# Layer 1's way from the output projection into the experts: a router in four column strips, x2 turned tile by tile, the first weight splits moved forward, the first gather evicted by halves

## The chip, the cores and the metric

One core of one Trainium2 chip runs the whole program. The metric is the device time of one execution in microseconds (us). The core's engines are TensorE (PE in the rows, PEld for its weight loads), VectorE (DVE), ScalarE (ACT), GpSimd (POOL) and SyncE (SP), which here only issues DMAs. The engines run their own instruction streams and meet at semaphores.

## The reference, cut to what matters

A two-layer backbone over 256 latent tokens and 256 context tokens, width 1024, float32. The part that concerns us is the end of layer 1, for the latent tokens alone:

```
h   = h + g1 * (concat(rmsnorm(y_conv), rmsnorm(y_attn)) @ w_out)      # output projection
xn2 = rmsnorm(h, norm2_g) * (1 + sc2) + sh2                            # "x2" in the kernel
logits = xn2 @ router                                                  # 256 x 8
top_v, top_i = top_k(logits, 2);  gates = softmax(top_v)
for e in range(8):                                                     # experts, D_FF_EXPERT = 1408
    out += combine[:, e] * ((silu(xn2 @ w1[e]) * (xn2 @ w3[e])) @ w2[e])
h   = h + g2 * out
```

## The kernel before

Activations are kept with the 1024 channels on the partitions, as KT = 8 tiles of 128 channels by tokens. A float32 product is made of three matmuls (lines 300, 301, 302): both operands are split into a high part, a rounded copy made by ScalarE, and a low part, the difference made by VectorE. Each weight chunk therefore passes DMA (SyncE's queue), ScalarE (line 267 or 1106), VectorE (line 273 or 1113) and then TensorE.

**Output projection of layer 1** (OUT_CH = 4 chunks of 256 columns). After chunk j TensorE increments `gemm_done`; VectorE adds two tiles of h (line 1771, `h_mixed1`); ScalarE squares them (line 489); TensorE sums the squares with a matrix of ones (line 528). At the end ScalarE takes the root (line 509), VectorE inverts it (line 534), and the eight tiles of x2 are made in turn: VectorE multiplies (line 549), ScalarE adds the shift (line 521). Beside that TensorE transposes h (line 948) for the later residual, ScalarE copies it into `htok` (line 960), VectorE writes eight diagonal tiles holding g2 (line 1777) and TensorE spreads them over the partitions with ones (line 953) into PSUM banks 4 and 5.

**Router** (`route_pe`, `route_act`, `route_dve`). When all of x2 is there, TensorE makes the logits with x2 as the stationary operand: for each 128-token block b and tile k a matmul of 128x128 weights against 8 moving columns (line 922; 16 products, 32 instructions). Then it transposes x2 (line 929) into banks 0 to 3; ScalarE copies each block to `x2t_h` (line 966), VectorE makes `x2t_l` (line 1011). VectorE runs a chain of small dependent steps (lines 985 to 1007) from the logits to `selected`; TensorE ranks the tokens within each expert by five small products (lines 935 to 939); VectorE turns ranks into positions (line 1014) and writes `pick_r`, the 0/1 matrix that picks the tokens of two experts (line 1352).

**Gather.** TensorE multiplies `x2t_h` and `x2t_l` by `pick_r` (line 1125, 32 matmuls of 256 columns for a pair of experts) into banks 0 to 3. ScalarE copies the whole (128x2048) to `xg_h` (line 1340), VectorE makes `xg_l` (line 1345), and TensorE waits for `xg_l` before the first expert.

**Experts.** The weights come in chunks through a ring of MRING = 6 slots (`mraw`, and `mwl` in the same place) with three places for the high part (`mwh`). For an up chunk (w1 and w3 of one k tile, 128x2816, 1.4 MB, two DMAs by line 1074) TensorE runs 18 matmuls; gate products go to banks 0 to 2 and the others to banks 3 to 5. SyncE loads chunk c when chunk c-6 is done (`mgemm`), except for the first six: chunks 0 to 2 are loaded behind the last w_out load, 3 to 5 after the last product of the output projection. ScalarE splits chunk c+2 when chunk c-1 is done. Before the change the split of expert chunk 0 stands behind the x2 tiles on ScalarE, and at the head of `route_dve` on VectorE; that of chunk 1 stands behind the router's steps.

Every engine's order is written out by hand; nothing is planned at run time. A second pass through the experts exists for the case that one expert gets more than 128 tokens; it isn't taken with this input.

Of the kernel before, what the change touches and what calls it, by code (L numbers as in the profile page):

```python
# [70 lines left out]
C_ALL = C_EPS + 1  # L71


def constant_table(np):
# [10 lines left out]
    for p in range(P):  # L85

        if p % 32 < 16:
            t[p + 16, C_ROT + p] = -1.0
        else:
            t[p - 16, C_ROT + p] = 1.0  # L90
        for g in range(2):

            t[HD * g + p % HD, C_DUP + (2 * g + p // HD) * P + p] = 1.0
        t[HD * (p // HD):HD * (p // HD + 1), C_BONES + p] = 1.0
        t[p, C_ID + p] = 1.0
        t[p, C_TRI + p + 1:C_TRI + P] = 1.0
    t[:, C_ONES:C_ONES + P] = 1.0
# [22 lines left out]
def hybrid_backbone(nc, x, c, ctx, c_ctx, w_ada, b_ada, norm1_g, norm2_g, w_in, conv_w, q_norm_g, k_norm_g,  # L120
# [5 lines left out]
    with ExitStack() as stack:  # L126
# [54 lines left out]
        wl, o = at("wl", o, [P, 2, SLOT], F32R)  # L181
        ada, o = at("ada", o, [P, 2, D])
# [524 lines left out]
        def att_act(act, layer):  # L707
            us = units(layer)
            for u in range(len(us) + AFTER):
                if u < len(us):  # L710
# [3 lines left out]
                    act.wait_ge(sem(f"negm{layer}"), u + 1)  # L714
                    if u >= 2:
# [5 lines left out]
                                   scale=-1.0).then_inc(sem(f"es{layer}"), 1)  # L721
                if 1 <= u < len(us) + 1 and u % 2:
                    pt_copy(act, layer, u - 1, lambda o, i: act.activation(o, i, ACT.Copy))
                if 2 <= u < len(us) + 2:
# [3 lines left out]
                    act.wait_ge(sem(f"rden{layer}"), v + 1)  # L728
# [4 lines left out]
        def att_dve(dve, layer):  # L733
            us = units(layer)
            for u in range(len(us) + AFTER):
                if u < len(us):
# [4 lines left out]
                        sem(f"mx{layer}"), 1)  # L741
                    dve.wait_ge(sem(f"mx{layer}"), u + 1)
                    i = layer * HEADS + hd
                    dve.tensor_scalar(negm[:, u:u + 1], mx[:, u:u + 1], -SCALE, nsink[:, i:i + 1], ALU.mult,
                                      ALU.min).then_inc(sem(f"negm{layer}"), 1)
                if 1 <= u < len(us) + 1:
                    v = u - 1
                    dve.wait_ge(sem(f"es{layer}"), v + 1)
                    dve.tensor_tensor(rden[:, v:v + 1], rsum[:, v:v + 1], esink[:, v:v + 1], ALU.add).then_inc(
                        sem(f"den{layer}"), 1)  # L750
                    if v % 2:
                        pt_copy(dve, layer, v, dve.tensor_copy)
                    dve.wait_ge(sem(f"den{layer}"), v + 1)
                    dve.reciprocal(rden[:, v:v + 1], rden[:, v:v + 1]).then_inc(sem(f"rden{layer}"), 1)
# [163 lines left out]
        def route_pe(pe):  # L918
            pe.wait_ge(sem("xh"), 7 * KT)
            for b in range(2):  # L920
                for k in range(KT):
                    last = pe.matmul(ps[:, 6, b * EXPERTS:(b + 1) * EXPERTS], x2[:, k, b * P:(b + 1) * P],
                                     router[:, k, :], start=k == 0, stop=k == KT - 1)
            last.then_inc(sem("logits"), 1)
            pe.wait_ge(sem("htok"), 2)
            for b in range(2):
                for k in range(KT):
                    a = (k % 4) * P
                    last = pe.transpose(ps[:, 2 * b + k // 4, a:a + P], x2[:, k, b * P:(b + 1) * P], ident)
                last.then_inc(sem("x2t_ps"), 1)  # L930
# [10 lines left out]
            pe.wait_ge(sem("x2t_l"), 2)  # L941
# [21 lines left out]
        def route_act(act):  # L963
            for b in range(2):
                act.wait_ge(sem("x2t_ps"), b + 1)
                act.activation(x2t_h[:, b, :], ps[:, 2 * b:2 * b + 2, :].rearrange("p a b -> p (a b)"),
                               ACT.Copy).then_inc(sem("x2t_h"), 1)
            act.wait_ge(sem("top"), 1)
# [3 lines left out]
            act.wait_ge(sem("g2_ps"), 1)  # L972
            act.activation(g2b[:, :], ps[:, 4:6, :].rearrange("p a b -> p (a b)"), ACT.Copy).then_inc(sem("g2b"), 1)
# [3 lines left out]
        def route_dve(dve):  # L977
# [5 lines left out]
            m_lo(dve, 0, 0, 0, 0)  # L983
            dve.wait_ge(sem("logits"), 1)
            link(dve.tensor_copy(route[:, R_LG, :, :].rearrange("p b e -> p (b e)"), ps[:, 6, 0:2 * EXPERTS]))
# [23 lines left out]
            for b in range(2):  # L1009
                dve.wait_ge(sem("x2t_h"), b + 1)  # L1010
                dve.tensor_tensor(x2t_l[:, b, :], ps[:, 2 * b:2 * b + 2, :].rearrange("p a b -> p (a b)"),
                                  x2t_h[:, b, :], ALU.subtract).then_inc(sem("x2t_l"), 1)
# [102 lines left out]

        def pairs(q):
            return EXPERTS // 2 * q

        def gather(pe, q, nth):
            pe.wait_ge(sem("pick"), pairs(q) + nth + 1)  # L1120
            for m in range(KT):
                o = ps[:, m // 2, (m % 2) * 2 * P:(m % 2 + 1) * 2 * P]
                for b in range(2):
                    for i, part in enumerate((x2t_h, x2t_l)):
                        last = pe.matmul(o, part[:, b, m * P:(m + 1) * P],  # L1125
                                         pick_r[:, b, :, :].rearrange("p x s -> p (x s)"), start=b == 0 and i == 0,
                                         stop=b == 1 and i == 1)
            last.then_inc(sem("xg_ps"), 1)

        def up_chunk(pe, q, e, kind, k, odd):  # L1130
# [752 lines left out]
```

## Time and profile before

| | us |
|---|---|
| median of 3 runs | 1339.59 |
| range | 1337.99 to 1341.67 |
| the profiled execution's own time | 1339.04 |
| its span, first to last instruction | 1337.3 |
| PE busy | 1227.3 (92%) |
| DVE busy | 919.3 (69%) |
| ACT busy | 599.9 (45%) |
| mean granted TensorE clock, of 2.4 GHz | 0.963 |

The profile is of one execution. Times in its rows are us from the start of the span. The granted clock of a stretch is given as a share of 2.4 GHz: 0.50 is 1.2 GHz, 1.00 is 2.4 GHz. A busy PE includes the time in which its results drain, so the steps between starts tell more than the durations. The output projection of layer 1 lies at 846 to 875 us, the way into the experts at 875 to 909 us, the experts at 909 to 1337 us.

### The profile page before, as it was taken

Reading aid. Unit: us, or ns where it says so; the run is one execution under the profiler, and the core shown is the slowest. Engines: PE = TensorE matmul, PEld = TensorE weight load, DVE = VectorE, ACT = ScalarE, POOL = GpSimd, SP = SyncE. Lnnn points to the kernel's source line nnn. Section 1 sums busy time; section 2 is a strip of 40 time slices with the busy share of each in tenths; the row PEclk is TensorE's granted clock in tenths of the full one; section 3 lists DMA queues with packets and bytes.
Section 4 is the critical chain, followed back from the end, with each engine's and each line's share of the span. In section 5 each row is a group of like instructions: output and inputs, shape, how many; then the busy total and the mean of one; then the engine's idle time right before and its main releaser. Section 6 shows DMA issues by size and latency. Waiting matters only on the chain.

```text
span 1337.3 us, 15478 instructions
## 1 busy us (share of the span) xinstructions
PE 1227.3 (92%) x5844; PEld 987.6 (74%) x5844; DVE 919.3 (69%) x1023; ACT 599.9 (45%) x681; POOL 45.3 (3%) x88
## 2 busy tenths in 40 slices
PE   3787979798999999999997999888899999999997
PEld 2566737575788887688884886787788888888785
DVE  3679748776766663244537467666789889889888
ACT  3431316832423211222215346545676767666663
POOL 0000100000100000000000000000000000000000
PEclk9898989899999999999999999978899999999999
DMA  9554630043565553243440340335789989989991
GB/s 354 184 173 132 198 95 1 1 145 107 172 205 175 201 189 126 95 141 141 163 134 19 124 158 1 143 149 196 298 322 352 353 299 351 344 309 360 334 346 59
DMA packets 99000, 255.83 MB, mean 191 GB/s; under 512 B 6718, under 2 KB 56054, under 8 KB 97782
## 3 DMA queue, kind: packets, MB, share of 16 engines
q1 hardware_dynamic: 86080, 212.89, 44.5%
q0 software_dynamic: 11520, 41.95, 9.0%
q8 instruction: 39, 0.64, 0.2%
q10 hardware_dynamic: 1334, 0.13, 0.1%
q14 instruction: 27, 0.22, 0.1%
HBM read 253.90 MB, written 1.05 MB: 191 GB/s over the span
## 4 chain that ended last, share of the span: by engine, by line
PE 69%; DVE 16%; DMA 5%; ACT 4%; issue 4%; ACTq 0%; SPq 0%; DVEq 0%
PE ps L300 19%; PE ps L301 19%; PE ps L302 19%; DMA ada<-in_w_ada_dram 3%; DVE acc_mix L381 2%; DVE wl L273 2%; PE ps L700 2%; PE ps L672 2%; DVE rstd L630 2%; PE ps L407 2%; DVE mwl L1113 2%; DMA raw<-in_w_in_dram 2%; DVE tmp L549 1%; PE ps L1125 1%; ACT mwh L1106 1%
## 5 line engine op out<-in xcount | busy, mean ns | idle before, releaser
L1113 DVE TENSOR_TENSOR mwl<-mraw,mwh 128x2816 fp32r<-128x2816 f32 (+1 forms) x96 | 294.7, 3088 | 63.6 <-ACT mwh L1106 63.6
L300 PE MATMUL ps<-xh,wh 128*128 128x512 f32 (+1 forms) x768 | 291.3, 379 | 37.3 <-DVE wl L273 20.8
L301 PE MATMUL ps<-xl,wh 128*128 128x512 f32 (+1 forms) x768 | 284.2, 370 | 0.0
L302 PE MATMUL ps<-xh,wl 128*128 128x512 f32 (+1 forms) x768 | 283.9, 370 | 0.0
L1106 ACT ACTIVATE mwh<-mraw 128x2816 fp32r<-128x2816 f32 (+1 forms) x96 | 245.1, 2557 | 73.9 <-PE ps L302 73.7
L273 DVE TENSOR_TENSOR wl<-raw,wh 128x2048 fp32r<-128x2048 f32 x59 | 135.1, 2290 | 148.9 <-ACT wh L267 148.8
L300 PEld LDWEIGHTS ps<-xh,wh 128*128 128x128 f32 x768 | 149.8, 195 | 70.9 <-issue 32.8
L301 PEld LDWEIGHTS ps<-xl,wh 128*128 128x128 f32 x768 | 149.9, 195 | 23.9 <-issue 1.2
L302 PEld LDWEIGHTS ps<-xh,wl 128*128 128x128 f32 x768 | 149.4, 195 | 23.3
L267 ACT ACTIVATE wh<-raw 128x2048 fp32r<-128x2048 f32 x59 | 112.6, 1908 | 111.0 <-PE ps L302 98.3
L300 PE MATMUL ps<-mwh,xg_h 128*128 128x512 f32 (+1 forms) x384 | 146.8, 382 | 8.1 <-DVE xg_l L1345 4.3
L302 PE MATMUL ps<-mwh,xg_l 128*128 128x512 f32 (+1 forms) x384 | 145.6, 379 | 0.0
L301 PE MATMUL ps<-mwl,xg_h 128*128 128x512 f32 (+1 forms) x384 | 145.5, 379 | 0.0
L300 PEld LDWEIGHTS ps<-mwh,xg_h 128*128 128x128 f32 x384 | 73.4, 191 | 20.7 <-DVE xg_l L1345 4.5
L381 DVE SCALAR_TENSOR_TENSOR acc_mix<-ada,cs,acc_mix 128x1024 f32<-128x1024 f32 x56 | 68.8, 1280 | 21.1 <-DMA ada<-in_w_ada_dram 20.7
L301 PEld LDWEIGHTS ps<-mwl,xg_h 128*128 128x128 f32 x384 | 73.4, 191 | 11.9
L302 PEld LDWEIGHTS ps<-mwh,xg_l 128*128 128x128 f32 x384 | 73.2, 191 | 10.8
L300 PE MATMUL ps<-mwh,ht_h 128*128 128x512 f32 x176 | 69.2, 393 | 5.1 <-DVE mwl L1113 4.9
L381 DVE SCALAR_TENSOR_TENSOR acc<-ada,cs,acc 128x1024 f32<-128x1024 f32 x56 | 69.0, 1278 | 0.0
L301 PE MATMUL ps<-mwl,ht_h 128*128 128x512 f32 x176 | 68.7, 390 | 0.0
L302 PE MATMUL ps<-mwh,ht_l 128*128 128x512 f32 x176 | 68.6, 390 | 0.0
L1676 ACT ACTIVATE z<-ps 128x1024 f32<-128x1024 f32 (+1 forms) x18 | 15.0, 833 | 119.2 <-PE ps L302 119.2
(209 smaller groups left out, 1599.5 us busy)
## 6 DMA issues: line engine op xcount, KB each, us to landing
mraw<-in_moe_w_dram SPq DMA_DIRECT2D x128, 704.0 KB, 6.4
ada<-in_w_ada_dram POOLq DMA_DIRECT2D x80, 512.0 KB, 4.6
raw<-in_ffn_w_dram SPq DMA_DIRECT2D x33, 1024.0 KB, 5.1
mraw<-in_moe_w_dram SPq DMA_DIRECT2D x24, 1024.0 KB, 6.3
mraw<-in_moe_w_dram SPq DMA_DIRECT2D x40, 512.0 KB, 7.2
raw<-in_w_in_dram SPq DMA_DIRECT2D x18, 1024.0 KB, 5.2
raw<-in_w_out_dram SPq DMA_DIRECT2D x8, 1024.0 KB, 5.7
ada_a<-in_w_ada_dram SPq DMA_DIRECT2D x4, 1024.0 KB, 8.2
```

The costliest lines, as they stand in the source:

```text
L267: act.activation(wh[:, s, :], raw[:, s, :], ACT.Copy).then_inc(sem("hi_done"), 1)
L273: dve.tensor_tensor(wl[:, s, :], raw[:, s, :], wh[:, s, :], ALU.subtract).then_inc(sem("lo_done"), 1)
L300: pe.matmul(out_ap, lh, rh, start=first, stop=False)
L301: pe.matmul(out_ap, lh, rl, start=False, stop=False)
L302: return pe.matmul(out_ap, ll, rh, start=False, stop=last)
L381: last = dve.scalar_tensor_tensor(a, ada[:, t % 2, :], scalar, a, ALU.mult, ALU.add)
L407: last = pe.matmul(ps[0:n, SUM_BANK, :], const[:, a:a + n], acc_at(phase, s, gi)[:, half * 512:(half + 1) * 512], start=v == 0 and half == ...
L630: dve.reciprocal(rstd[:, j % 2, 0:w], std[:, j % 2, 0:w]).then_inc(sem("qk_rcp"), 1)
L672: last = pe.matmul(s, z[:, 12 + hd // 2, b * P:(b + 1) * P], kd[:, hd // (HEADS // N_KV), hd % 2, k0 * P:k1 * P], start=True, stop=True)
L700: last = pe.matmul(ps[:, 4 + v % 2, 0:HD], pt[:, v % 2, i * P:(i + 1) * P], vtok[:, k0 + i, g * HD:(g + 1) * HD], start=i == 0, stop=i == ...
L1106: act.activation(mwh[:, c % 3, 0:n], mraw[:, m_slot(c), 0:n], ACT.Copy).then_inc(sem("mhi"), 1)
L1113: dve.tensor_tensor(mwl[:, m_slot(c), 0:n], mraw[:, m_slot(c), 0:n], mwh[:, c % 3, 0:n], ALU.subtract).then_inc(sem("mlo"), 1)
```

## The change

The table of constants gains 8 columns (`C_SEL`): a 1 at row p, column p mod 32, where p mod 32 < 8. A tile `router_w` holds the router's weights padded to 32 columns, `lg_part` the partial logits. Several semaphores of the attention are shared between the layers, with their counts shifted.

In the output projection of layer 1, VectorE fills `router_w` after chunk 0's h tiles, and after chunk 2's makes the low part of expert chunk 0 and the g2 diagonals; ScalarE makes the high parts of expert chunks 0 and 1 there.

```diff
                     if j < OUT_CH - 1 or layer == 0:
                         split_hi(act, n + j + 1)
+                    if layer and j == OUT_CH - 1:
+                        m_hi(act, 0, 0, 0, 0)
                     if j >= 1:
                         norm_sq(act, (layer, 1), 2 * j - 2, 2 * j)
+                    if layer and j == OUT_CH - 1:
+                        m_hi(act, 0, 0, 0, 1)
                 norm_sq(act, (layer, 1), KT - 2, KT)
                 norm_act(act, (layer, 1), residual_act if layer else None)
-                if layer:
-                    m_hi(act, 0, 0, 0, 0)
...
-                if layer:
-                    for k in range(KT):
-                        last = dve.tensor_scalar(ada[:, 0, k * P:(k + 1) * P], ident, modc(1, 0, G2, k), None,
-                                                 ALU.mult)
-                    last.then_inc(sem("g2_diag"), 1)
+                    if layer and j == 0:
+                        dve.memset(router_w[:, :, :], 0.0).then_inc(sem("router_w"), 1)
+                        dve.wait_ge(sem("router_w"), 1)
+                        dve.tensor_copy(router_w[:, :, 0:EXPERTS], router[:, :, :]).then_inc(sem("router_w"), 1)
+                    if layer and j == OUT_CH - 2:
+                        m_lo(dve, 0, 0, 0, 0)
+                        for k in range(KT):
+                            last = dve.tensor_scalar(ada[:, 0, k * P:(k + 1) * P], ident, modc(1, 0, G2, k), None,
+                                                     ALU.mult)
+                        last.then_inc(sem("g2_diag"), 1)
```

The router's weights become the stationary operand and x2 moves. Tile k goes to the column strip k mod 4, and its partial logits to 32 partitions of bank 6; tiles 0 to 3 and 4 to 7 are added in place. VectorE copies the four strips out, and two products with `C_SEL` add them and turn them to tokens by experts. x2 is transposed tile by tile as it arrives.

```diff
         def route_pe(pe):
-            pe.wait_ge(sem("xh"), 7 * KT)
-            for b in range(2):
-                for k in range(KT):
-                    last = pe.matmul(ps[:, 6, b * EXPERTS:(b + 1) * EXPERTS], x2[:, k, b * P:(b + 1) * P],
-                                     router[:, k, :], start=k == 0, stop=k == KT - 1)
-            last.then_inc(sem("logits"), 1)
+            pe.wait_ge(sem("router_w"), 2)
             pe.wait_ge(sem("htok"), 2)
-            for b in range(2):
-                for k in range(KT):
+            for k in range(KT):
+                pe.wait_ge(sem("xh"), 6 * KT + k + 1)
+                if k == 3:
+                    route_strips(pe, 0)
+                elif k == KT - 1:
+                    route_strips(pe, 4)
+                for b in range(2):
                     a = (k % 4) * P
                     last = pe.transpose(ps[:, 2 * b + k // 4, a:a + P], x2[:, k, b * P:(b + 1) * P], ident)
-                last.then_inc(sem("x2t_ps"), 1)
+            last.then_inc(sem("x2t_ps"), 1)
+            pe.wait_ge(sem("lg_part"), 1)
+            for b in range(2):
+                last = pe.matmul(ps[:, 6, b * EXPERTS:(b + 1) * EXPERTS], lg_part[:, b * P:(b + 1) * P],
+                                 const[:, C_SEL:C_SEL + EXPERTS], start=True, stop=True)
+            last.then_inc(sem("logits"), 1)
...
+        def route_strips(pe, k0):
+            for k in range(k0, k0 + 4):
+                s = 32 * (k - k0)
+                last = pe.matmul(ps[s:s + 32, 6, 0:SEQ], router_w[:, k, :], x2[:, k, :], start=k0 == 0, stop=k0 > 0)
+            if k0:
+                last.then_inc(sem("logits"), 1)
```

On VectorE the low part of block 0 of the turned x2 (`low(0)`) now stands between the copy of the strips and the small steps, that of block 1 (`low(1)`) where both stood. On ScalarE the copy of g2 out of banks 4 and 5 stands ahead of the exponentials.

```diff
-            m_lo(dve, 0, 0, 0, 0)
             dve.wait_ge(sem("logits"), 1)
+            dve.tensor_copy(lg_part[:, :], ps[:, 6, 0:SEQ]).then_inc(sem("lg_part"), 1)
+            low(0)
+            dve.wait_ge(sem("logits"), 2)
             link(dve.tensor_copy(route[:, R_LG, :, :].rearrange("p b e -> p (b e)"), ps[:, 6, 0:2 * EXPERTS]))
```

The first gather writes its halves into banks 6, 7 and 4, 5, and each half is split by itself; ScalarE makes the high part of chunk 2 ahead of them, VectorE the low part of chunk 1. The gate arithmetic moves behind them. The first expert's first chunk starts after the first half, and only its last piece (banks 4 and 5) waits for the second. The up products of a piece now go to neighbouring banks 2p and 2p+1.

```diff
-            m_hi(act, q, 0, 0, 1)
-            xg_act(act, q, 0)
+                m_hi(act, q, 0, 0, 1)
+            m_hi(act, q, 0, 0, 2)
+            for half, banks in enumerate(XG0):
+                act.wait_ge(sem("xg_ps"), gathers(q, half))
+                act.activation(xg_0(xg_h, half), ps[:, banks, :], ACT.Copy).then_inc(sem("xg_h"), 1)
...
-            else:
+            m_lo(dve, q, 0, 0, 1)
+            for half, banks in enumerate(XG0):
+                dve.wait_ge(sem("xg_h"), gathers(q, half))
+                dve.tensor_tensor(xg_0(xg_l, half), ps[:, banks, :], xg_0(xg_h, half), ALU.subtract).then_inc(
+                    sem("xg_l"), 1)
+            if q == 0:
                 gates_dve(dve)
-            m_lo(dve, q, 0, 0, 1)
-            xg_dve(dve, q, 0)
...
-            for a, n in PIECES:
+            for p, (a, n) in enumerate(PIECES):
+                if kind == 0 and k == 0 and p == NP - 1:
+                    pe.wait_ge(sem("xg_l"), gathers(q, 1))
                 for part in range(2):
                     o = part * F_EXP + a
-                    last = product(pe, x, (w[0][:, o:o + n], w[1][:, o:o + n]), ps[:, a // 512 + NP * part, 0:n],
+                    last = product(pe, x, (w[0][:, o:o + n], w[1][:, o:o + n]), ps[:, 2 * (a // 512) + part, 0:n],
```

## Rows read from the trace of the kernel before

**Rows 1.** Windows: us, then busy us of PE, PEld, DVE, ACT, POOL; clock; DMA share; GB/s
```profile
875.40:909.40 34.00, 24.41 (x130) 23.32 (x129) 23.81 (x56) 20.07 (x23) 2.28 (x4) 0.67 0.33 128
949.00:1000.00 51.00, 50.56 (x247) 43.39 (x247) 39.53 (x21) 32.10 (x17) 0.00 (x0) 0.97 0.79 288
```
**Rows 2.** Waits from 909 us on: engine line <- releaser: us in total, times, longest
```profile
ACT mwh L1106 <- PE ps L302: 73.7, 54, 6.4
```
**Rows 3.** Waits of SyncE's DMA queue from 875 us on
```profile
SPq L1074 <- PE ps L302: 240.0, 59, 37.4
```
**Rows 4.** Chain that ended last, 875 to 910 us: start us, us, what
```profile
878.98 1.67 DVE rstd L534
...
881.19 3.31 ACT x L521 x8
...
884.54 7.00 PE ps L922 x32
891.54 3.52 PE ps L929 x16
...
898.68 6.48 PE ps L1125 x32
905.18 1.89 ACT xg_h L1340
907.09 2.30 DVE xg_l L1345
909.44 0.80 PE ps L300
```
**Rows 5.** Timeline of VectorE: start us, us, engine line op [idle before <-releaser]
```profile
868.81 0.88 DVE L1771 SCALAR_TENSOR_TENSOR h<-ps,mod,h 128x256 f32<-128x256 f32 x2 [2.06 <-PE ps L302]
876.21 2.76 DVE L1777 TENSOR_SCALAR ada<-const,mod 128x128 f32<-128x128 f32 x8
...
887.03 3.09 DVE L1113 TENSOR_TENSOR mwl<-mraw,mwh 128x2816 fp32r<-128x2816 f32 x1 [3.10 <-ACT mwh L1106]
891.58 0.17 DVE L985 COPY route<-ps 128x16 f32<-128x16 f32 x1 [1.45 <-PE ps L922]
...
893.48 0.17 DVE L1003 TENSOR_TENSOR route<-route 128x16 f32<-128x16 f32 x1
...
896.14 1.23 DVE L1011 TENSOR_TENSOR x2t_l<-ps,x2t_h 128x1024 fp32r<-128x1024 f32 x1 [0.41 <-ACT x2t_h L966]
897.28 0.16 DVE L1014 TENSOR_TENSOR route<-route,ps 128x16 f32<-128x16 f32 x1
...
897.56 0.86 DVE L1352 TENSOR_SCALAR pick_r<-const,route 128x128 fp32r<-128x128 f32 x4
```
**Rows 6.** Timeline of ScalarE
```profile
893.38 1.02 ACT L966 ACTIVATE x2t_h<-ps 128x1024 fp32r<-128x1024 f32 x1 [6.45 <-PE ps L929]
...
896.12 1.28 ACT L970 ACT_TABLE_LOAD   x1
...
915.88 2.56 ACT L1106 ACTIVATE mwh<-mraw 128x2816 fp32r<-128x2816 f32 x1 [6.38 <-PE ps L302]
919.70 2.56 ACT L1106 ACTIVATE mwh<-mraw 128x2816 fp32r<-128x2816 f32 x1 [1.27 <-PE ps L302]
```
**Rows 7.** Timeline of TensorE
```profile
19.55 1.92 PE L390 MATMUL ps<-ada_a,cs_wide 128*32 128x512 f32 x16 [0.78 <-DVE h L1744]
...
877.77 1.91 PE L948 MATMUL ps<-const,h 128*128 128x128 f32 x16
...
894.84 0.43 PE L935 MATMUL ps<-route,const 128*128 128x8 f32 x2
...
896.40 0.57 PE L939 MATMUL ps<-route,const 128*128 128x8 f32 x2
```
**Rows 8.** Windows again: the granted clock is the number before the DMA share
```profile
883.00:884.00 1.00, 0.00 (x0) 0.00 (x0) 0.93 (x3) 1.00 (x4) 0.00 (x0) 0.81 1.00 417
...
904.00:906.00 2.00, 1.14 (x9) 0.94 (x8) 0.29 (x1) 0.82 (x1) 0.00 (x0) 0.98 0.00 0
...
914.00:916.00 2.00, 2.00 (x11) 1.82 (x10) 0.00 (x0) 0.12 (x1) 0.00 (x0) 0.92 0.00 0
```
**Rows 9.** Line 1074 in 857.3 to 858 us: the second DMA of expert chunk 0
```profile
L1074 SPq DMA_DIRECT2D mraw<-in_moe_w_dram x1: 2155/2155/2155, 857.1 to 857.1; - x1
DMA to landing us min/median/max: 8.7/8.7/8.7
```
**Rows 10.** Groups by shape: xcount, busy us, mean ns, idle before
```profile
L300 PE MATMUL ps<-mwh,xg_h 128*128 128x512 f32 x256 | 103.3, 403 | 8.1 <-DVE xg_l L1345 4.3 <-DVE hg L1320 3.9
...
L300 PE MATMUL ps<-mwh,ht_h 128*128 128x512 f32 x176 | 69.2, 393 | 5.1 <-DVE mwl L1113 4.9
```

More of the change, by code:

```diff
@@ L70 @@
 C_EPS = C_SLIDE + 31
-C_ALL = C_EPS + 1
+C_SEL = C_EPS + 1
+C_ALL = C_SEL + EXPERTS
 def constant_table(np):
@@ L96, in constant_table @@
         t[p, C_TRI + p + 1:C_TRI + P] = 1.0
+        if p % 32 < EXPERTS:
+            t[p, C_SEL + p % 32] = 1.0
     t[:, C_ONES:C_ONES + P] = 1.0
@@ L181, in hybrid_backbone @@
         wl, o = at("wl", o, [P, 2, SLOT], F32R)
+        router_w, o2 = at("router_w", o + D * 4, [P, KT, 32])
+        lg_part, _ = at("lg_part", o2, [P, SEQ])
         ada, o = at("ada", o, [P, 2, D])
@@ L713, in att_act @@
                     n = (k1 - k0) * P
-                    act.wait_ge(sem(f"negm{layer}"), u + 1)
+                    act.wait_ge(sem("negm"), NU * layer + u + 1)
                     if u >= 2:
@@ L1008, in route_dve @@
                                    ALU.add))
[L1009 to L1012, printed above, removed]
+            low(1)
             dve.wait_ge(sem("rank_ps"), 1)
@@ L1114, in m_lo, with gathers @@
                               ALU.subtract).then_inc(sem("mlo"), 1)
+        def gathers(q, part):
+            return (EXPERTS // 2 + 1) * q + part + 1
         def pairs(q):
@@ L1121, in gather @@
             for m in range(KT):
-                o = ps[:, m // 2, (m % 2) * 2 * P:(m % 2 + 1) * 2 * P]
+                bank = m // 2 if type(nth) is not int or nth else (6, 7, 4, 5)[m // 2]
+                o = ps[:, bank, (m % 2) * 2 * P:(m % 2 + 1) * 2 * P]
                 for b in range(2):
@@ L1127, in gather @@
                                          stop=b == 1 and i == 1)
+                if type(nth) is int and nth == 0 and m == KT // 2 - 1:
+                    last.then_inc(sem("xg_ps"), 1)
             last.then_inc(sem("xg_ps"), 1)
@@ L1188, in m_pe @@
                     if not odd:
-                        pe.wait_ge(sem("xg_l"), pairs(q) + pair + 1)
+                        if kind == 0:
+                            pe.wait_ge(sem("xg_l"), gathers(q, 0))
+                        else:
+                            pe.wait_ge(sem("xg_l"), gathers(q, pair + 1))
                 up_chunk(pe, q, e, kind, k, odd)
@@ L1343, in xg_dve @@
         def xg_dve(dve, q, nth):
-            dve.wait_ge(sem("xg_h"), pairs(q) + nth + 1)
+            dve.wait_ge(sem("xg_h"), gathers(q, nth + 1))
             dve.tensor_tensor(xg_l[:, :, :].rearrange("p k s -> p (k s)"), flat(ps, 0, 4),
@@ L1399, in final_dve @@
             spot_dve(dve, last - 1, spot)
-            dve.wait_ge(sem("xg_ps"), pairs(q + 1))
+            dve.wait_ge(sem("xg_ps"), gathers(q, EXPERTS // 2))
             spot_dve(dve, last, spot7)
@@ L1441, in final_sp, with xg_0 @@
                 down_load(sp, q, EXPERTS, d - (MCH - KT), d)
+        XG0 = (slice(6, 8), slice(4, 6))
+        def xg_0(t, half):
+            return t[:, half * KT // 2:(half + 1) * KT // 2, :].rearrange("p (a k) s -> p a (k s)", a=2)
         def pass_sp(sp, q):
```

38 lines of the change are left out of this document (21 added, 17 removed).

## The prediction, made before the changed kernel was run

> **What bounds the kernel now.** The windows view comes first: in a stretch of the experts (949 to 1000 us) TensorE is busy 50.56 of 51.00 us [rows 1], while between the output projection and the experts (875.4 to 909.4 us) it is busy 24.41 of 34.00 us at a mean clock of 0.67. The reader is to see that the experts are bound by TensorE and that the 34 us ahead of them are a chain. The waits confirm the first: from 909 us on ScalarE's splits of expert weights wait for TensorE (73.7 us in 54 waits), the wait list names no DMA, and SyncE's queue waits 240.0 us for TensorE before it may load [rows 2, 3]. So an earlier first product also starts the refilling of the ring earlier, and what is won ahead of the experts should stay won to the end. The chain of waits then gives the links [rows 4]: x2's eight tiles (881.19), the logits on TensorE (7.00 us), the transposes of x2 (3.52), a stretch over the router's steps up to 898.68, the gather (6.48), its high part (1.89), its low part (2.30), the first expert product at 909.44. Chunk 0 then lasts until ScalarE is released for its next split at 915.88, 6.44 us, against 3.82 for the next one (919.70 - 915.88) [rows 6]: the clock. It fell about 2 us after TensorE's last work on h and g2 (0.81 in 883 to 884 us), stayed at 1.2 GHz through 13 us of small products and transposes, came back only late in the gather (0.98 from 904), fell again while TensorE waited for the low part, and was 0.92 in 914 to 916 [rows 8].
>
> **Step A, the end of the output projection.** Added on ScalarE: two splits of 2.5 us (rows 6 have 2.56 for the same shape). Chunk 0's second DMA starts at 857.1 and lands 8.7 us later, 865.8 [rows 9]; its split runs to 868.4, the second one fits between the squares, ahead of 876.3. Added on VectorE after its h tiles of chunk 2 (868.81 + 0.88 = 869.7): the low part 3.09 and the g2 diagonals 2.76 [rows 5], until 875.5. Its next work, the last h tiles, is due at about 875.4, so this costs 0.1 us; the cover is TensorE's fourth chunk, and it is just used up. It pays off in the next link: the reciprocal (878.98) now waits behind the diagonals, which end at 876.21 + 2.76 = 878.97, and would start at 878.5 otherwise (root ready). Without a row for a later landing I bound this step by +2 us (chunk 0 lands 3 us later than above, 1.3 us of it free) and -0.5; I take the nearest row's: -0.4. The fill of `router_w` falls into VectorE's gap behind chunk 0 and costs nothing; without the gap, some 0.5 us (two small copies, an estimate from the 0.17 us of one).
>
> **Step B, from the last tile of x2 to the gather.** Before, 884.54 to 898.68, 14.1 us [rows 4]. After:
> - Four strips of tiles 4 to 7. The nearest row is the layer-0 modulation, 8 products of 32 stationary and 512 moving columns in four column strips: 16 instructions in 1.92 us [rows 7], so four strips of 512 cost 0.9 us and of 256 about 0.45 at 2.4 GHz, 0.9 at 1.2 GHz. I take 0.5.
> - The two transposes of tile 7: 16 took 1.91 us at 2.4 GHz [rows 7], so 0.24, with the drain 0.3. The other seven pairs and the first four strips lie between arrivals: 3.31/8 = 0.41 us per tile against 0.24 of work.
> - ScalarE's `x2t_h` of block 0, 1.02 [rows 6], and `low(0)`, 1.23 [rows 5], with a hand-over 2.35. The copy of the strips (about 0.4, between the 0.17 for 16 columns and 1.23 for 1024) and the two products with `C_SEL` (at most 0.9, four instructions like those of rows 7) run beside these 2.35 us and end first. This is the added wait: the router's steps on VectorE are queued behind `low(0)`.
> - Steps from the logits to `selected`: 891.58 to 893.65, 2.07 [rows 5].
> - Ranks: before, the first weights were loaded at 894.63 and the last product ended at 896.97, 2.34 us with 10 instructions at 1.2 GHz [rows 7]. VectorE's `low(1)` (1.23) lies beside them. I take 2.35, as TensorE will have stood idle before; 1.2 if the clock is up.
> - Position and pick: 897.28 to 898.42, 1.14 [rows 5]. Before, the gather waited 0.2 us more for ScalarE's copy of g2 (the table load of 1.28, rows 6, stands ahead of it); after, that copy is long done.
> - Four hand-overs of under 0.1 us: 0.3.
> Sum 0.5 + 0.3 + 2.35 + 2.07 + 2.35 + 1.14 + 0.3 = 9.0. Saved 5.1; bounds 3.5 (clock low from the first tile on: the arrivals no longer cover TensorE) and 6.3.
>
> On the strips a rule weighs against the rows. TensorE: Matmul & The Clock Gate, Part 3, in the Trainium skill says that a weight load overlaps running matmuls only where the row groups differ; these four strips share all rows, so they would run in turn, 1.7 us for 0.45, and the saving of step B would be some 1.3 us less. The row of layer 0 has the same form (all 128 rows, 32 columns) and shows overlap: in turn its eight products would need 6.8 us, not 1.92. The row decides for me.
>
> **Step C, gather to the first product.** Before, 898.68 to 909.44, 10.8 us [rows 4]: 6.5 + 1.89 + 2.30. After: the first half of the gather 3.4, its high part 1.0 and low part 1.2 (half the elements; the shapes of rows 5 and 6), hand-overs 0.2: 5.8. TensorE isn't free before its second half is done, 6.5 at 1.2 GHz, so 6.1 with the clock rising on the way. Ahead of them ScalarE has g2, the exponentials and the split of chunk 2 (about 5 us from 887) and VectorE the low part of chunk 1 (3.09 behind the pick), both done before their half arrives. Saved 4.7, bounds 4.3 (all at 1.2 GHz) and 6.4 (all at 2.4).
>
> **Step D, chunk 0.** Before, 6.44 us. After, TensorE goes from the gather straight into the product, so the clock, which rose after 5.4 us of gather before (898.7 to 904), should be up by about then. Chunk 0 takes 3.82 plus 0.2: saved 2.4; bounds 0 and 2.6. The last piece's wait is covered: two pieces take 2.8 us, the second half's split 2.4 behind the gather's end. Chunk 1 is split; chunk 2's low part follows the gate steps on VectorE and is ready about 7 us after the first product, when due at 7.7; without that cover it costs tenths. Later chunks follow `mgemm` as before.
>
> **The sum.** 0.4 + 5.1 + 4.7 + 2.4 = 12.6 us off this execution's own 1339.04 (its span 1337.3 and 1.7 around it): 1326.4. The median shown, 1339.59, lies 0.55 above that execution, so 1327.0.
>
> **Rivals.**
> 1. The clock falls already while x2's tiles arrive, as TensorE then works with a gap behind every pair of transposes. For it: before, the fall came at 883 to 884 us [rows 8], ahead of the last tile. Against: before, TensorE stood wholly idle from 881.5. Tiles then take 0.44 each for 0.41, strips 0.9 each: about 1.8 us more, or, if instead the clock comes back only in chunk 0, up to 2.4. Together or apart, 1329 to 1331. The Trainium skill's page TensorE: Matmul & The Clock Gate, Part 1, has throttled as the default and activity as what releases it, which decides neither way; the rows don't either.
> 2. VectorE's last h tiles wait for the moved split, because expert chunk 0 lands late behind w_out: 1 to 2 us lost, 1328 to 1329. Against it, the landing in rows 9.
> 3. The gain is given back in the experts because the weights can't come faster: 288 GB/s there [rows 1], 417 in the loads at 883 us [rows 8]. Against it, rows 2 and 3, and that the refilling starts earlier by as much. It would leave 0 to 3 us of gain: 1337 to 1339.
> 4. Slower: the up products now alternate between neighbouring banks in all 64 up chunks, and neighbours are filled while ScalarE and VectorE empty one. It cancels the gain from 12.6/64 = 0.2 us per chunk on; at 0.3 the time is 1346. Against it: the down products already alternate between banks 6 and 7 and take 393 ns a matmul, the up ones, three banks apart, 403 [rows 10].
>
> **Chances.** Forecast 0.60 (1324.5 to 1328.5), rival 1 0.20, rival 2 0.10, rival 3 0.06, rival 4 0.03, and 0.01 for the rest. This kernel's measurement tells about 0.3%, 4 us, from no change. The forecast and rivals 1 and 2 are faster by more than that, with 0.91 in all; rival 3 counts as the same, 0.06; slower 0.03. The range goes to the best bounds of the steps (0.5 + 6.3 + 6.4 + 2.6, not all at once: 1323.5) and over rivals 1 and 2 with the weak bound of step B, to 1332.0.
>
> **What would show it.** Right: a reciprocal at 878.5 with no diagonal before it; the last tile of x2 at 884.1; the eight strips in two groups of 0.45 us; a gather starting near 893.0 and a first expert product near 899.1 with no idle TensorE ahead; chunk 1 starting near 903 at 2.4 GHz; from there the same rows 12.6 us earlier. Wrong: strips in turn, logits that come later than `low(0)`, an idle TensorE between gather and product, a DMA among the releasers of ScalarE's splits, or up products above 403 ns.

## The result, and the profile after

The changed kernel takes 1328.1 us, median of 4 runs (1325.95 to 1328.76), against 1338.8 of 4 runs of the kernel before; the ratio is 0.9924 (95% interval 0.9902 to 0.9945), 10.2 us less, and 10.7 by the medians. Six further runs on another occasion gave 1328.4 and 0.9927 (0.9911 to 0.9943). Forecast were 1327.0 and 12.6 us less. So the sign and the range held; the gain came out some 2 us under the one worked out, and the question of the experiments is where those went. The first interval, 7.4 to 13.1 us, still holds the 12.6; the second, 7.6 to 11.9 us, doesn't.

The profiled execution took 1328.76 us, its span 1327.1 at a mean granted clock of 0.967. Below is its chain of waits from the last product of the output projection to the first expert product (start us, us, what). It answers [rows 4].

```profile
878.32 0.89 DVE h L1816 x2
...
884.36 1.11 PE ps L934 x6
885.47 0.60 PE ps L955 x8
886.07 1.02 PE ps L934 x8
887.10 0.58 PE ps L955 x8
887.67 0.38 PE ps L934 x2
888.08 1.94 ACT x2t_h L982 x2
...
896.03 3.77 PE ps L1149 x16
899.82 1.03 ACT xg_h L1494
900.88 1.24 DVE xg_l L1504
902.16 0.50 PE ps L305
```

The reader is to see three things. The 10.5 us of logits and transposes behind the last tile of x2 have become 1: strips (L955) and transposes (L934) run with the tiles. The gather is followed after 16 of its products by ScalarE and VectorE. And only half of the split is on the path. In the part left out the view goes over ScalarE's high part of chunk 2 (892.54, 2.45 us) into `pick_r` (895.02). That is a coincidence of 0.03 us: in the kernel `pick_r` waits only for VectorE's own position step, and that one for the ranks, as the next rows show.

The next rows are ScalarE's and VectorE's timelines (start us, us, engine line op, idle before and releaser); they answer [rows 5, 6].

```profile
881.37 1.75 DVE L539 RECIPROCAL rstd<-std 128x256 f32<-128x256 f32 x1 [2.18 <-ACT std L514]
887.74 0.42 DVE L1005 COPY lg_part<-ps 128x256 f32<-128x256 f32 x1 [1.33 <-PE ps L955]
889.13 1.22 DVE L1001 TENSOR_TENSOR x2t_l<-ps,x2t_h 128x1024 fp32r<-128x1024 f32 x1 [0.97 <-ACT x2t_h L982]
890.27 0.17 DVE L1008 COPY route<-ps 128x16 f32<-128x16 f32 x1
...
894.73 0.17 DVE L1034 TENSOR_TENSOR route<-route,ps 128x16 f32<-128x16 f32 x1 [0.93 <-PE ps L949]
...
906.33 2.56 ACT L1126 ACTIVATE mwh<-mraw 128x2816 fp32r<-128x2816 f32 x1 [3.27 <-PE ps L307]
910.16 2.56 ACT L1126 ACTIVATE mwh<-mraw 128x2816 fp32r<-128x2816 f32 x1 [1.27 <-PE ps L307]
```

The steps start behind `low(0)` (890.27), VectorE then waits 0.93 us for the ranks, and expert chunk 0 is done at 906.33, 4.17 us after its first product, where it took 6.44. The windows (the granted clock is the number before the DMA share) say why, and answer [rows 8]:

```profile
886.00:888.00 2.00, 2.00 (x22) 1.21 (x18) 0.67 (x3) 0.98 (x3) 0.00 (x0) 1.00 1.03 428
888.00:890.00 2.00, 0.65 (x5) 0.52 (x4) 1.03 (x2) 1.92 (x3) 0.00 (x0) 1.00 1.02 425
890.00:892.00 2.00, 0.00 (x0) 0.00 (x0) 1.86 (x15) 1.98 (x3) 0.00 (x0) 0.53 0.13 51
...
898.00:900.00 2.00, 2.00 (x11) 2.00 (x10) 0.89 (x1) 0.18 (x1) 0.00 (x0) 0.50 0.00 0
900.00:902.00 2.00, 1.99 (x15) 1.79 (x14) 1.12 (x1) 0.84 (x1) 0.00 (x0) 0.91 0.00 0
902.00:904.00 2.00, 1.84 (x8) 1.55 (x9) 1.01 (x2) 1.03 (x1) 0.00 (x0) 1.00 0.00 0
```

TensorE stayed at 2.4 GHz through all tiles of x2 and fell only when it waited for `selected`; it came back within the gather, so chunk 0 ran at 2.4 GHz. In the experts the waits and the shapes read as before ([rows 2, 10]): ScalarE's splits wait for TensorE, no DMA is named, and a product of 512 columns into neighbouring banks takes 398 ns, not more.

```profile
ACT mwh L1126 <- PE ps L307: 69.9, 54, 3.9
```
```profile
L305 PE MATMUL ps<-mwh,xg_h 128*128 128x512 f32 x256 | 101.9, 398 | 4.0 <-DVE hg L1352 3.8 <-DVE xg_l L1504 0.2
```

To read all the traces alike I cut each at two instants: the last product of the output projection (start of VectorE's last h tiles) and the end of expert chunk 0 (ScalarE's first split behind the gather's). This gives three stretches: ahead, the way in, and the experts.

| kernel | ahead | way in | experts | span |
|---|---|---|---|---|
| before, first trace | 875.4 | 40.5 | 421.4 | 1337.3 |
| changed, first trace | 878.3 | 28.0 | 420.8 | 1327.1 |
| again | 877.3 | 27.8 | 421.1 | 1326.2 |
| side_parts | 877.0 | 36.6 | 420.8 | 1334.4 |
| gather_whole | 878.9 | 33.8 | 421.3 | 1334.0 |
| late_splits | 878.2 | 31.8 | 420.7 | 1330.8 |
| before_again | 874.2 | 40.3 | 421.1 | 1335.5 |
| one_strip | 877.6 | 30.6 | 421.4 | 1329.6 |
| low_behind | 878.0 | 26.8 | 421.9 | 1326.7 |
| fill_clock | 876.2 | 26.9 | 422.0 | 1325.1 |
| shift_64 | 878.0 | 40.2 | 422.1 | 1340.4 |
| sel_built | 874.9 | 28.0 | 419.9 | 1322.8 |
| sel_built_low_behind | 876.3 | 26.8 | 421.3 | 1324.5 |
| old_router | 880.2 | 30.5 | 420.4 | 1331.2 |

The way in gained 12.5 us in the first pair of traces, which is the sum forecast (12.6). The stretch ahead, in which the forecast saw nothing, lost 2.9, and the experts gave 0.6.

### The profile page after: what moved, and what is told of

Its sections match the earlier page's. It is cut to its first block, busy times and chain, and to the rows that moved or that the text cites. A ratio compares the mean times of both kernels' runs of the same rounds, so it can differ in the third digit from the quotient of the medians.

```text
span 1327.1 us, 15460 instructions
## 1 busy us (share of the span) xinstructions
PE 1223.1 (92%) x5832; PEld 980.9 (74%) x5832; DVE 919.3 (69%) x1027; ACT 600.2 (45%) x682; POOL 45.0 (3%) x88
## 4 chain that ended last, share of the span: by engine, by line
PE 70%; DVE 16%; DMA 5%; ACT 4%; issue 4%; ACTq 0%; SPq 0%; DVEq 0%
PE ps L305 19%; PE ps L307 19%; PE ps L306 19%; DMA ada<-in_w_ada_dram 3%; DVE wl L278 2%; DVE acc_mix L386 2%; PE ps L705 2%; PE ps L677 2%; PE ps L412 2%; DVE rstd L635 2%; DMA raw<-in_w_in_dram 2%; DVE tmp L554 1%; ACT mwh L1126 1%; DVE mwl L1133 1%; PE ps L1149 1%
```

## The experiments

**The changed kernel again.** No edit.

> The changed kernel once more, to size it better than four runs do. Counted from the moment the last product of the output projection is done, the first trace gained 12.4 us to the end of expert chunk 0, the whole span 10.2: 2.9 us were lost ahead of that moment and 0.7 won in the experts. Theory S (the steps add up to 12.5 us, the rest is variation of the granted clock in code that didn't change): the mean over more runs comes nearer to 12.5, 11 to 13 us below the kernel before, and the time ahead of the last product of the output projection differs again, by 1 us or more, from both traces. Rival T (the change costs some 2 us elsewhere, by shared semaphores, the longer table or the neighbouring banks): 10 to 10.7 us below, and the last product again about 878.3 us.

Measured: 1328.4 (1326.7 to 1331.1), 10.1 us below the kernel before; last product at 877.3, way in 27.8. The gain didn't grow towards 12.5, which speaks for rival T; the last product, 1.0 and 1.9 us from those of the two traces before, is nearer to what theory S said of it.

**Side parts alone.** On the kernel before:

```diff
-C_ALL = C_EPS + 1
+C_SEL = C_EPS + 1
+C_ALL = C_SEL + EXPERTS
...
-                    act.wait_ge(sem(f"negm{layer}"), u + 1)
+                    act.wait_ge(sem("negm"), NU * layer + u + 1)
...
-ps[:, a // 512 + NP * part, 0:n]
+ps[:, 2 * (a // 512) + part, 0:n]
```

> The kernel before with only the side parts of the change: the longer table, the semaphores shared between the layers, and the up products in neighbouring banks. Theory S: 1339 us, within 1.5 us of the kernel before, up matmuls of 512 columns at 400 to 403 ns as before. Rival T: 1341 or more, 2 us slower. The fourth rival of the prediction (neighbouring banks cost): more than 403 ns a matmul, and from 0.05 us per chunk on 3 us or more slower.

Measured: 1340.4, ratio 1.0009 (0.9994 to 1.0024), so between 0.8 us faster and 3.2 slower: the time alone doesn't decide. The trace says more. The experts take 420.8 us and the products 401 ns (the row below, by shape), so the neighbouring banks cost nothing and the prediction's rival 4 is out. But the last product is at 877.0, 1.6 us later than in the first trace of before. And the way in took 36.6 us in the old order, 3.9 less than in that trace.

```profile
L303 PE MATMUL ps<-mwh,xg_h 128*128 128x512 f32 x256 | 102.6, 401 | 8.1 <-DVE xg_l L1348 4.3 <-DVE hg L1323 3.9
```

Most of those 3.9 us, 3.3, are the clock's. From its timeline of TensorE and its windows, to be held against the 7.00 us of [rows 4]; the last line is the same window in the first trace of before, at 0.50:

```profile
885.70 5.45 PE L925 MATMUL ps<-router,x 128*128 128x8 f32 x32 [2.67 <-ACT x L524]
```
```profile
886.00:888.00 2.00, 2.00 (x17) 2.00 (x17) 0.00 (x0) 2.00 (x1) 0.00 (x0) 0.86 1.03 428
```
```profile
886.00:888.00 2.00, 2.00 (x11) 2.00 (x11) 0.97 (x1) 0.93 (x1) 0.00 (x0) 0.50 0.70 290
```

The logits took 5.45 us as the clock fell within them and not ahead of them, the gather 5.39 for 6.48, chunk 0 5.77 for 6.44. Another 0.4 us is no clock: the last tile of x2 came 8.66 us behind the last product, for 9.08 in the first trace of before.

**The first gather evicted whole.** On the changed kernel:

```diff
+            act.wait_ge(sem("xg_ps"), gathers(q, 1))
             for half, banks in enumerate(XG0):
-                act.wait_ge(sem("xg_ps"), gathers(q, half))
...
-                dve.wait_ge(sem("xg_h"), gathers(q, half))
+                dve.wait_ge(sem("xg_h"), gathers(q, 1))
...
-                            pe.wait_ge(sem("xg_l"), gathers(q, 0))
+                            pe.wait_ge(sem("xg_l"), gathers(q, 1))
```

> The changed kernel, but both halves of the first gather are split only when the whole gather is done, and the first product waits for all of it. By the steps: the split of both halves takes about 2 x 1.03 on ScalarE with VectorE one half behind, 3.4 us from the end of the gather to the first product, in place of 0.2. TensorE stands idle for it; if the clock falls in that time chunk 0 takes up to 6.4 us in place of 4.2, else 4.2. So 3.2 to 5.4 us slower than the changed kernel: 1331 to 1333.5. A rival (the halves are worth nothing, as the experts' weights come no earlier): no difference.

Measured: 1334.8, ratio 0.9973 (0.9960 to 0.9986), 6.4 us slower than the changed kernel, above the 3.2 to 5.4 expected; way in 33.8 for 27.9. Its chain:

```profile
896.63 5.96 PE ps L1149 x32
902.62 1.95 ACT xg_h L1494 x2
904.59 2.37 DVE xg_l L1504 x2
907.00 0.50 PE ps L305
```

From the gather's end to the first product it is 4.4 us, not 3.4, since the edit lets VectorE begin only when both high parts are done; and the clock fell in that wait, so that chunk 0 took 5.74 us for 4.17:

```profile
908.00:910.00 2.00, 2.00 (x7) 1.54 (x6) 1.95 (x3) 0.00 (x0) 0.00 (x0) 0.50 0.00 0
```

Of the parts undone one at a time, the halves are worth most, and about a quarter of their 5.9 us (1.6) is chunk 0 at the lower clock.

**The splits back in their old places.** `m_hi(0)` behind the x2 tiles, `m_lo(0)` ahead of the copy of the strips, the g2 diagonals behind the last h tiles, `m_hi(1)` ahead of `m_hi(2)`:

```diff
+            m_lo(dve, 0, 0, 0, 0)
             dve.wait_ge(sem("logits"), 1)
             dve.tensor_copy(lg_part[:, :], ps[:, 6, 0:SEQ]).then_inc(sem("lg_part"), 1)
```

> The changed kernel with the first splits and the g2 diagonals back in their old places (chunk 0's high part behind the x2 tiles on ScalarE, its low part ahead of the router's steps on VectorE, chunk 1's high part ahead of chunk 2's). By the steps: ScalarE's split 2.55 us starts when the last x2 tile is done and holds up the first x2t_h by about 1.5 us; VectorE's low part (3.09 behind it) ends 5.7 us after the last x2 tile, where the copy of the strips was due at 0.8: 4.9 us later; the reciprocal 0.4 later; low(0) then needs no wait, 1 us back. 4 to 5 us slower than the changed kernel: 1332 to 1333. A rival (ahead of x2 nothing is won as VectorE's last h tiles wait for the moved work): less than 2 us slower.

Measured: 1332.7, ratio 0.9960 (0.9945 to 0.9974), 4.3 us slower than the changed kernel; way in 31.8, 3.9 more. As expected, but for one term: the last x2 tile came 8.7 us behind the last product here as well, so the diagonals didn't delay the reciprocal. The chain shows where the 4 us are:

```profile
883.58 3.31 ACT x L526 x8
886.88 2.45 ACT mwh L1127
889.43 3.09 DVE mwl L1134
892.52 0.34 DVE lg_part L1006
```

**The kernel before again.** No edit.

> The kernel before, once more with a trace. In the first trace of before the stretch from the last product of the output projection to the end of expert chunk 0 took 40.5 us, in side_parts, whose order there is the same, 36.6; with the change it took 28.0 and 27.8. Theory C (the step that missed is the base of the sum: the first trace of before had an unlucky clock in that stretch): the stretch takes between 36 and 40.5 us and is not 40.5 again, and what differs lies in the router's products and transposes, the gather and chunk 0, at the granted clock of each. Rival T (the change costs 2 us elsewhere): 40 us or more again, as in the first trace; then side_parts was the exception. The time is within 0.3% of the other runs of before in both.

Measured: 1338.0, ratio 1.0006 (0.9995 to 1.0016) against the other runs of before. The way in took 40.3 us, nearly the 40.5 of the first trace, with logits of 6.99 us. Theory C expected it not to be near 40.5 again: as stated it falls. What is left of it is that one trace of four with the old order (side_parts) had a better clock; the mean of the four is 39.4. The lists of runs bear out that share. Of 67 executions of the kernel before on four later occasions, 51 had a mean granted clock below 0.965 and a span of 1337.2 us on the mean, and 16 had 0.965 or more and 1334.2. The trace of side_parts (0.967) is of the second kind, the other three (0.963) of the first. The lists don't say in which stage these executions differ. The last product was at 874.2, again ahead of all kernels with the longer table (the 873.8 that shift_64's expectation gives for this trace is 0.4 too early).

**One column strip.** On the changed kernel:

```diff
-                s = 32 * (k - k0)
-                last = pe.matmul(ps[s:s + 32, 6, 0:SEQ], router_w[:, k, :], x2[:, k, :], start=k0 == 0, stop=k0 > 0)
+                last = pe.matmul(ps[0:32, 6, 0:SEQ], router_w[:, k, :], x2[:, k, :], start=k == 0, stop=k == KT - 1)
```

> The changed kernel with all eight router products in one column strip of 32 (one accumulation, the sum over strips gone), so that they can't overlap. A product of 256 columns took 0.43 us at 2.4 GHz where the squares are summed, so four in turn take 1.7 in place of 0.57: 1.15 more for each group, and the first group isn't hidden either if TensorE has no slack between the tiles (in the changed kernel's trace it works without a gap from 884.3 on). Strips overlap, no slack: 2.3 us more from the last x2 tile to the gather. Strips overlap, slack for the first group: 1.2 more. If strips never overlapped: no difference.

Measured: way in 30.6, 2.6 us more; ratio 0.9945 (0.9930 to 0.9959) against 0.9927 (0.9911 to 0.9943), some 2.4 us slower by the ratios and 1.1 by the medians, with intervals that overlap. The eight instructions of a group take 1.91 us in one strip; in the changed kernel's timeline of TensorE they take 0.64 in four.

```profile
884.70 1.91 PE L954 MATMUL ps<-x,router_w 128*32 128x256 f32 x8
```
```profile
885.43 0.64 PE L955 MATMUL ps<-x,router_w 128*32 128x256 f32 x8
```

Strips that share all 128 rows overlap. Their eight weight loads, 106 to 109 ns each, are also done within 0.16 us, while the first products already run. The rule of the Trainium skill (TensorE: Matmul & The Clock Gate, Part 3) that a weight load overlaps running matmuls only where the row groups differ doesn't fit these rows: read as the prediction reads it, the strips would run in turn and the two rows would be alike.

**low(0) behind the router's steps.** On the changed kernel:

```diff
-            low(0)
             dve.wait_ge(sem("logits"), 2)
...
+            low(0)
             low(1)
             dve.wait_ge(sem("rank_ps"), 1)
```

> The changed kernel with low(0), the low part of block 0 of the turned x2, moved from ahead of the router's small steps to behind them, next to low(1). In the changed kernel's trace the logits are there at 888.8, the steps start at 890.3 behind low(0); afterwards both low parts (2 x 1.23) lie beside the ranks on TensorE (2.35). So the gather starts 1.2 to 1.4 us earlier, first product 6.1 us behind it as before: about 1.3 us faster than the changed kernel. A rival (TensorE is shorter idle, 2.1 in place of 3.6 us, so the clock stays up): the ranks take 1.2, but the low parts then end last, so still 1.3 here, and the gather may run at 2.4 GHz, 1.7 more. The other rival (the low parts end last by so much that nothing is won): 0.

Measured: 1326.5, 1.9 us below the changed kernel by the medians and 1.2 by the ratios (0.9918, 0.9903 to 0.9933, so the intervals overlap); way in 26.8 for 27.9. Its gather started 7.8 us behind the last x2 tile in place of 9.0, as the first expectation said; the clock fell nevertheless (0.50 from 890 us).

**Filler products.** low_behind, and eight matmuls into a free bank:

```diff
+            pe.wait_ge(sem("mlo"), 1)
+            for i in range(8):
+                pe.matmul(ps[:, 7, :], mwh[:, 0, 0:P], mwh[:, 0, 0:512], start=True, stop=True)
             pe.wait_ge(sem("selected"), 1)
```

> low_behind with eight matmuls of 512 columns into a free bank between the logits and the ranks, whose output nobody reads: some 1.9 us of work where TensorE stood idle 2.1 us. If the clock is what sets the ranks and the gather: it stays at 2.4 GHz (1.00 in the windows), the ranks take 1.2 us in place of 2.35 (hidden beside the low parts), the gather 4.1 in place of 5.7, and the first product follows the gather's start by 4.4 to 4.6 us in place of 6.1: 1.5 us faster than low_behind, 2.8 than the changed kernel. If the clock falls all the same in the 1.3 us between ranks and gather, or because the ranks' 8 columns don't count as work: no gain over low_behind. If the fillers run at 1.2 GHz (3.4 us) they delay the ranks: 1.3 us slower than low_behind.

Measured: 1325.5, ratio 0.9914 (0.9899 to 0.9929), way in 26.9: nothing over low_behind that can be told. Windows:

```profile
888.00:890.00 2.00, 1.78 (x13) 1.30 (x12) 1.90 (x7) 1.98 (x2) 0.00 (x0) 1.00 0.04 17
890.00:892.00 2.00, 0.18 (x2) 0.09 (x1) 1.97 (x6) 1.99 (x4) 0.00 (x0) 0.84 0.00 0
...
894.00:896.00 2.00, 2.00 (x12) 2.00 (x11) 1.50 (x1) 0.00 (x0) 0.00 (x0) 0.50 0.00 0
```

The ranks ran at 2.4 GHz, but the low parts end last, and the clock fell in the 2.5 us wait for the pick behind them, before the gather. Fillers there as well weren't tried.

**64 bytes left free in SBUF.** On the kernel before:

```diff
         const, o = at("const", 0, [P, C_ALL])
+        o += 64
```

> The kernel before, with 64 bytes left free behind the table of constants in SBUF, so that every later tile lies 64 bytes further on, as with the change; the table itself as before. In the traces so far the eight kernels with the longer table reach the last product of the output projection at 876.2 to 878.9 us, the two with the short one at 873.8 and 875.4, some 3 us apart, and nearly all of it is there by 175 us, in layer 0's input projection, where nothing in the change stands. Theory P (the place of the tiles in SBUF costs it): the last product at 877 or later, 1.5 to 3 us slower than the kernel before. Rival B (the longer table or its load costs it): 874 to 875.5, no difference in time. Rival V (neither; chance): anywhere between.

Measured: 1341.0 against 1339.4, ratio 1.0004 (0.9992 to 1.0015). The time doesn't tell 0 from 2 us. The trace is in the late group: last product at 878.0. Two lines of its chain of waits, and the same two of before_again's:

```profile
37.45 1.92 ACT wh L268
...
86.81 5.48 DMA ada<-in_w_ada_dram
```
```profile
36.31 1.92 ACT wh L267
...
84.49 4.46 DMA ada<-in_w_ada_dram
```

**The selection columns built on the chip.** On the changed kernel, table as long as before:

```diff
-C_SEL = C_EPS + 1
-C_ALL = C_SEL + EXPERTS
+C_ALL = C_EPS + 1
...
+                        for i in range(1, 4):
+                            dve.tensor_tensor(sel[:, :], ident[:, 0:EXPERTS] if i == 1 else sel[:, :],
+                                              ident[:, 32 * i:32 * i + EXPERTS], ALU.add).then_inc(sem("sel"), 1)
```

> The changed kernel with the table of constants as long as before, and the 8 columns that add the strips made on VectorE by three small adds of identity columns, in the same gap as router_w. The tiles up to ada then lie where they did before. Theory P or B (the table's 8 columns cost some 3 us in layer 0): last product at 874 to 875.5, so 2 to 3 us faster than the changed kernel, 1325.5 to 1326.5, and 12 to 13 us below the kernel before, which is what the steps gave. Rival V (chance): as the changed kernel, 1328.

Measured: 1325.2 (1323.4 to 1327.2), ratio 0.9897 (0.9882 to 0.9911), 14 us below the kernel before; last product at 874.9, way in 28.0. It is 2.9 and 3.2 us below the changed kernel's two medians, at or just beyond the upper end of the 2 to 3 that theories P and B said; the intervals of the ratios (0.9911 to 0.9943 for the changed kernel) only just touch. Its first weight split started at 36.2 us, in the group with the old places.

> sel_built with low(0) behind the router's small steps, as in low_behind, whose stretch from the last product to the end of chunk 0 was 26.8 us against 28.0 and 27.8. Theory P or B with both edits adding: 1324.3 to 1325.3, 1.2 us below sel_built, the fastest so far. Rival V: 1326.5, as low_behind.

The two edits together: 1325.4 (1324.9 to 1326.2), ratio 0.9894 (0.9880 to 0.9909). Way in 26.8 as in low_behind, last product at 876.3. The edits don't add in the time: it is no faster than sel_built alone. Its interval lies clear of that of the changed kernel's six runs.

**The old router.** On the changed kernel:

```diff
-                if k == 3:
-                    route_strips(pe, 0)
-                elif k == KT - 1:
-                    route_strips(pe, 4)
...
+            for b in range(2):
+                for k in range(KT):
+                    last = pe.matmul(ps[:, 6, b * EXPERTS:(b + 1) * EXPERTS], x2[:, k, b * P:(b + 1) * P],
+                                     router[:, k, :], start=k == 0, stop=k == KT - 1)
```

> The changed kernel with the logits made the old way, x2 stationary and 8 moving columns, 32 instructions behind the last pair of transposes; x2 is still turned as it arrives, low(0) still stands ahead of the steps. In the traces of before those products took 7.00, 6.99 and (side_parts, clock up at first) 5.45 us. In the changed kernel the last pair of transposes would end 0.4 us after the last x2 tile (no strips), low(0) ends 3.4 us after it. Clock stays up (products 3.5 us): logits at 3.9, steps start 0.5 us later than now, so the strips were worth half a us. Clock falls as it did before (5.5 to 7 us): logits at 5.9 to 7.4, so 2.5 to 4 us slower than the changed kernel. As TensorE works on 8 columns only, I expect the second, with the last product to end of chunk 0 at 30.5 to 32 us in place of 28.0.

Measured: 1330.7, ratio 0.9940 (0.9924 to 0.9957), 2.3 us slower than the changed kernel by the medians, with intervals that overlap; way in 30.5 for 27.9. The clock fell within the products, which took 5.40 us:

```profile
889.24 5.40 PE L934 MATMUL ps<-router,x 128*128 128x8 f32 x32
```
```profile
890.00:892.00 2.00, 2.00 (x15) 2.00 (x14) 1.23 (x1) 2.00 (x3) 0.00 (x0) 0.70 1.03 428
```

## Why the prediction was right, and which steps missed

**The bound.** Right. The experts took 420.8 us from the end of chunk 0 in the changed kernel against 421.4, and 419.9 to 422.1 in all traces. What was won ahead of them stayed won; rival 3 (given back to the DMA) is out, as is rival 4.

**Step A, -0.4.** The number came out in the first pair (9.08 and 8.66 us from the last product to the last x2 tile), and in that trace of before the reciprocal did wait for the diagonals. But this was the one trace alone: before_again, side_parts and shift_64, with the diagonals in the old place, also took 8.66 to 8.67. So the term is 0 in three traces of four, and that it came out in the first pair was luck. The cover wasn't just used up either: the eight diagonals took 1.65 us in their new place, not 2.76, and VectorE stood idle 1.16 us ahead of its last h tiles. Rival 2 did not happen: ScalarE's split of chunk 0 started at 868.9, for 865.8 forecast, and waited 0.94 us for the load; but the last product came 2.9 us later as well, and the low part ran directly behind chunk 2's h tiles.

**Step B, 9.0 us from the last tile to the gather.** 9.05 measured (886.98 to 896.03). The terms too: a group of strips 0.6 (0.5 forecast), `low(0)` as the added wait in front of the steps, ranks 2.3 at 1.2 GHz, pick as before. late_splits and old_router show that the parts hang together: each alone undone costs 3.9 and 2.6 us. Rival 1 did not happen: 1.00 through all tiles. The gaps that it supposes between the pairs of transposes weren't there, as h's transposes and the g2 products kept TensorE from the first tiles and it then had work without a gap until 888.05. Whether the clock would have held with gaps wasn't tried.

**Step C, 6.1 us to the first product.** 6.13 measured.

**Step D, 3.8 plus 0.2 for chunk 0.** 4.17 measured, 2.3 us saved for 2.4.

**The sum.** Here are the two misses. First, its base was one execution: its way in of 40.5 us is the longest of four with that order (40.5, 40.3, 40.2, 36.6), mean 39.4. Three of the four are close to it, so the trace wasn't an odd one; what the base left out is the quarter of the executions with a better clock. Against the changed order (28.0, 27.8, and 28.0 in sel_built) the gain is 11.5 us on the mean, not 12.5. Second, a line of the diff that the prediction didn't cost at all: the table of constants is 8 columns (32 bytes, rounded up to 64) longer, so that every later tile lies 64 bytes further on in SBUF. The ten traces with that place reach the last product at 876.2 to 880.2 us, mean 878.0; the four with the old place at 874.2 to 876.3, mean 875.2. All of it is there in layer 0 already, by the start of its attention (VectorE's first maximum at 193.7 and 196.5 us on the mean). A third is there at ScalarE's first weight split, which starts at 36.25 to 36.48 us in all four traces with the old place (before, before_again, sel_built, sel_built_low_behind) and at 37.12 to 37.56 in all ten with the other, so that the groups don't overlap. 11.5 less 2.8 is 8.7; measured by the ratios were 10.2 and 9.8, with intervals of 2.9 and 2.1 us to either side. (In the chances, forecast and rivals 1 and 2 add up to 0.90, not 0.91.)

**What is shown and what stays open.** That the later start goes with the place and not with the table's length is shown by shift_64, the only trace in which the place alone was changed (37.45 us). How much time it costs is open: side_parts and shift_64 say 1.2 and 0.5 us with intervals of 2.0 and 1.5 to either side. Held against the kernel before on the same occasion, with those executions alone, on both sides, whose mean clock was below 0.965, their spans are 1.3 us (9 against 15) and 1.0 us longer (10 against 16), together 1.1 with some 1.0 to either side. The changed kernel and sel_built lie some 3 apart. In the chains of waits the delay sits in loads: the piece that waits for layer 0's first w_in chunk is 20.55 to 20.77 us long in the four traces with the old place and 21.01 to 21.50 in the ten, the one of the small loads ahead of it 5.43 to 5.67 and 5.86 to 6.12. Why 64 bytes would delay a load is open; nothing in the rows names it.

## What to carry to other kernels

A stage in which TensorE stands idle can be worth more than its length: its first work after the wait may run at half its clock (chunk 0 in 5.74 us for 4.17 in gather_whole), so work that arrives in halves is worth splitting even if the second half comes no sooner. Take the base of a sum for such a stage from several traces, since the clock alone moved it by over 3 us of 40. And cost every line of a diff, the layout too: a few constants that shift all later tiles are an edit to every load, and building them on the chip in a gap of VectorE took some 3 us less here, with intervals that just touch.

## What the runs showed of the hardware that was not expected

- The place of tiles in SBUF, 64 bytes on, went with a first split 0.9 us later and a last product 2.8 us later (differences of the means of 10 and 4 traces); of a time of that size the comparisons are undecided.
- Eight diagonal tiles of 128x128 on VectorE took 2.65 to 2.76 us where GpSimd cleared `ytok` beside them (876.4 to 878.6 in the first trace of before), and 1.65 without it. GpSimd's four pieces took 2.28 to 2.43 us beside the diagonals and 1.91 without them. The expert loads ran beside the slow diagonals too (300 GB/s in 876.2 to 879.0) and hardly beside the fast ones (25 GB/s in 874 to 876, none in 876 to 878). Only the coincidence is shown.
- The granted clock fell from 1.00 to 0.50 while TensorE was busy without a gap on the router's 32 instructions of 8 moving columns (old_router, side_parts). In side_parts TensorE had stood idle for 2.67 us ahead of them; in old_router it came straight from the transposes of x2.
